# One GpSimd subtraction for each weight tile instead of four

## The chip, the core and the metric

The kernel runs on one core of a Trainium2 chip. The metric is the device time of one execution in microseconds (us). Three executions of the kernel before took 1775.25, 1775.81 and 1778.91 us; the median is 1775.81 us.

## What is computed

Two transformer blocks in float32, on 256 tokens of width 1024. The first has three kinds of attention (softmax with forget gates, a gated delta rule, stick breaking), gates that mix them, cross attention over 256 memory tokens, and a feed-forward part with a short convolution. The second has a retention mixer with a convolution and a mixture of 64 experts. Cut to what the change touches, everything ahead of the experts is products of this form:

```python
h = rmsnorm(x, norm_mix[l])
... = split_projection(h @ w_in[l])
mixed = (g[..., 0, :] * (ya @ w_oa[l]) + g[..., 1, :] * (yb @ w_ob[l]) + g[..., 2, :] * (yc @ w_oc[l]))
x = x + mixed @ w_out[l]
u = causal_dwconv(h @ w_up, conv_w) + conv_b
a, b = jnp.split(u, 2, axis=-1)
return (jax.nn.silu(a) * b) @ w_down
```

## The kernel before

**Weights as units.** All dense weights are cut into 101 units of 128 partitions x 2048 float32 columns (1 MB each), listed in `UNITS` in the order in which TensorE (PE) uses them. A product in float32 is made of three products in the rounded type fp32r: each factor is split into a high part (the value rounded to fp32r) and a low part (what the rounding left). `product` issues the three matmuls: high x high (L282), high weight x low input (L283), low weight x high input (L284). A unit is 16 chunks of such triples, 48 matmuls with 256 columns.

**The pipeline of one unit** goes over four engines, each with its own list of instructions written out by hand and held in order by semaphores:

1. SyncE (SP) starts the DMA of unit n into one of five places of the ring `w_raw`, once PE has finished unit n-5.
2. ScalarE (ACT) writes the high part `w_high` (L872, function `ahead`), one instruction on 128x2048. The ring `w_high` has three places, so ACT first waits until PE has finished unit n-3. These calls stand at fixed points between ACT's other work.
3. GpSimd (POOL) waits for `w_high` and subtracts: `w_low = w_raw - w_high`, written over the raw data. This is all that POOL does in the kernel, apart from four tiny fills at the start.
4. PE waits in `parts` (L277) for the semaphore `w_low`, and then runs the unit's 48 matmuls.

**The inputs** are split in the same way on the fly. VectorE (DVE) makes them: the norms in `normalise` (reciprocal at L1323, scaling at L1336, low part at L1333), and `split` (high part at L1345, low part at L1346) for `yb`, `mixed`, `act` and `cat`. Where PE needs such an input next, it waits for DVE. DVE also scales the normalised heads: L1398 and L1400 for the delta rule, L1431 for the forget-gate attention, L1613 for the memory attention. L1449 masks the matrix of each level of the triangular solver.

**The feed-forward part** goes in 11 pairs. For a pair, PE runs two `up` units and then one `down` unit; `down(j)` needs the activations 2j and 2j+1 in that order, each as f_act (L1658), act_high (L1345) and act_low (L1346) from DVE. DVE computes activation c only after the convolution taps (L1648) of up unit c+1.

**The experts** come after the dense part. Their weights (384 MB) stream from HBM, and POOL has nothing to do there.

Of the kernel before, what the change touches and what calls it, by code (L numbers as in the profile page):

```python
# [14 lines left out]
ALU = mybir.AluOpType  # L15
ACT = mybir.ActivationFunctionType
F32 = mybir.dt.float32
# [24 lines left out]
UNIT = 2048  # L42
RAW = 5
HIGH = 3
LOW_PARTS = 4

# [28 lines left out]
ORDER = {name: n for n, name in enumerate(UNITS)}  # L77


def program(nc, c1_in, c2_in, sm_in, rb_in, x_in, mem_in, dense_in, rows_w_in, router_w_in, experts_in, out):  # L80
    with ExitStack() as ctx:
        sems = {}

        def sem(name):
            if name not in sems:
                sems[name] = ctx.enter_context(nc.semaphore(name))
            return sems[name]
# [18 lines left out]
        def rounded(name, at, *shape):  # L106

            return placed(name, at, shape, F32R)

        def carve(stage, at, *parts):  # L110

            tensors = {}
            for name, *shape in parts:
                tensors[name] = placed(f"{stage}_{name}", at, shape)
                at += int(np.prod(shape))
            return tensors, at
# [6 lines left out]
        raw = carve("w", RING, ("raw", RAW, UNIT))[0]["raw"]  # L123
        w_low = rounded("w_low", RING, RAW, UNIT)
# [119 lines left out]
        def place(name):  # L244

            return (ORDER[name] - LAST - 1) % RAW
# [5 lines left out]
        def high(name):  # L252
            return w_high[:, ORDER[name] % HIGH, :]

        def low(name):
            return w_low[:, place(name), :]
# [15 lines left out]
        def _(pe):  # L272
            mm = nc.tensor.matmul

            def parts(name, kc):

                pe.wait_ge(sem("w_low"), LOW_PARTS * (ORDER[name] + 1))  # L277
                return [v.rearrange("p (k n) -> p k n", k=kc) for v in (high(name), low(name))]

            def product(ps, w, src, start, stop, **kw):  # L280
# [18 lines left out]
            def unit(name, src=HI, ready=None, order=range(DC)):  # L299

                w, seen = parts(name, DC), [0]
                ps = half(proj.fill(pe, name))
                for i in range(2):
                    for k in order:
                        chunk_ready(ready, k, seen)
                        last = product(ps[:, i, :], chunk_of(w, k, slice(i * P, (i + 1) * P)), chunk_of(src, k, slice(None)),
                                       k == order[0], k == order[-1])
                proj.filled(last, name)
                done[name] = proj.full(name)

            def unit_tok(name, src=HI):

                w = parts(name, DC)
                ps = half(proj.fill(pe, name))
                for t in range(TT):
                    for k in range(DC):
                        last = product(ps[:, t, :], chunk_of(src, k, slice(t * P, (t + 1) * P)), chunk_of(w, k, slice(None)),
                                       k == 0, k == DC - 1)
                proj.filled(last, name)
                done[name] = proj.full(name)  # L320

            def unit_o(tile, u, src, ready):

                name = f"{tile}_{u // 2}"
                w, seen = parts(name, H), [0]
                ps = half(proj.fill(pe, f"{tile}{u}"))
                for i in range(2):
                    n = 2 * (u % 2) + i
                    for k in range(H):
                        chunk_ready((ready, lambda k: k + 1) if u == 0 else None, k, seen)  # L330
                        last = product(ps[:, i, :], chunk_of(w, k, slice(n * P, (n + 1) * P)), chunk_of(src, k, slice(None)),
                                       k == 0, k == H - 1)
                proj.filled(last, f"{tile}{u}")
                done[name] = proj.full(f"{tile}{u}")
# [440 lines left out]
            with pe.Fori(0, n_iter) as i:  # L775
# [13 lines left out]
                for j in range(GROUP):  # L789
                    q = i * GROUP + (j + 1)  # L790
# [1086 lines left out]
        @block.gpsimd  # L1877
        def _(pool):

            for n, name in enumerate(UNITS):  # L1880
                pool.wait_ge(sem("w_high"), n + 1)
                for q in range(LOW_PARTS):
                    c = slice(q * UNIT // LOW_PARTS, (q + 1) * UNIT // LOW_PARTS)
                    nc.gpsimd.tensor_tensor(low(name)[:, c], raw[:, place(name), c], high(name)[:, c].bitcast(F32),  # L1884
                                            ALU.subtract).then_inc(sem("w_low"), 1)


        @block.sync
# [216 lines left out]
```

## Time and profile before

The profiled execution took 1775.25 us; its span from the first to the last instruction is 1773.5 us.

| engine | busy us | share of the span | instructions |
|---|---|---|---|
| PE matmul | 1359.8 | 77% | 13670 |
| DVE | 539.3 | 30% | 892 |
| ACT | 481.0 | 27% | 783 |
| POOL | 535.1 | 30% | 408 |

The page's slices show two stages:

```
PE   6998899888799997988856575657565766566655
POOL 5765145777389995771000000000000000000000
DMA  6432023444255553457699999999999999999995
```

Each digit is the busy share of one fortieth of the span, in tenths. In the first 19 slices or so PE is busy nearly all the time: the dense part. After it the DMA engines are full: the experts. POOL works in the first stage alone, where its share has to be read: 535 us of some 840.

### The profile page before, as it was taken

The page shows a single profiled execution, that of the slowest core. Times are in us where ns is not written, and L with a number is a line of the kernel's source. Part 1 is how long each engine was busy: PE and PEld are TensorE (multiplying, and loading weights), DVE is VectorE, ACT ScalarE, POOL GpSimd, SP SyncE. Part 2 cuts the span into 40 slices and gives each one's busy share as a digit, 9 for nine tenths or more (in the row PEclk, how much of TensorE's full clock was granted, in tenths as well). Part 3 has the DMA queues.
Part 4 walks back from the last instruction along what each step waited for, and adds up shares of the span by engine and source line. Part 5 has one row for each costly group of instructions (what it writes and reads, how often), then busy time and mean ns, then how long its engine had stood idle before and what let it go on. Part 6 is the DMA issues. An engine that isn't in the chain of part 4 may idle for free.

```text
span 1773.5 us, 31470 instructions
## 1 busy us (share of the span) xinstructions
PE 1359.8 (77%) x13670; PEld 1069.8 (60%) x13670; DVE 539.3 (30%) x892; ACT 481.0 (27%) x783; POOL 535.1 (30%) x408
## 2 busy tenths in 40 slices
PE   6998899888799997988856575657565766566655
PEld 5998799888699997977533343334233433333333
DVE  4374523757555664373201010101010101010102
ACT  4764366336454444442100000000000000000001
POOL 5765145777389995771000000000000000000000
PEclk9999999999999998988988888889888988798888
DMA  6432023444255553457699999999999999999995
GB/s 270 167 126 99 25 96 118 145 166 140 75 205 190 181 179 116 149 216 323 268 432 431 431 434 428 434 429 432 431 428 434 429 433 429 431 432 427 434 429 228
DMA packets 34775, 517.29 MB, mean 292 GB/s; under 512 B 3858, under 2 KB 3986, under 8 KB 4882
## 3 DMA queue, kind: packets, MB, share of 16 engines
q1 hardware_dynamic: 34706, 516.32, 71.5%
q8 instruction: 50, 0.82, 0.2%
q14 instruction: 19, 0.16, 0.0%
HBM read 515.25 MB, written 1.05 MB: 291 GB/s over the span
## 4 chain that ended last, share of the span: by engine, by line
PE 42%; DMA 39%; DVE 12%; ACT 4%; issue 2%; POOL 1%; SPq 0%; DVEq 0%; ACTq 0%
DMA e_gu<-experts 39%; PE psum L771 11%; PE psum L282 8%; PE psum L283 8%; PE psum L284 8%; DVE all_sq L1323 3%; ACT w_high L872 1%; PE psum L488 1%; PE psum L341 1%; DVE m_mem L1336 1%; PE psum L472 1%; POOL w_low L1884 1%; PE psum L807 0%; DVE m_sq L1323 0%; DVE m_sq_q L1323 0%
## 5 line engine op out<-in xcount | busy, mean ns | idle before, releaser
L1884 POOL TENSOR_TENSOR w_low<-w_raw,w_high 128x512 fp32r<-128x512 f32 x404 | 534.9, 1358 | 273.6 <-ACT w_high L872 273.6
L771 PE MATMUL psum<-e_gu,x_xt 128*32 128x256 f32 x4096 | 297.1, 454 | 247.2 <-DMA e_gu<-experts 231.5
L771 PEld LDWEIGHTS psum<-e_gu,x_xt 128*32 128x32 f32 x4096 | 146.8, 130 | 389.4 <-DMA e_gu<-experts 254.7
L282 PE MATMUL psum<-h_high,w_high 128*128 128x256 f32 x1024 | 297.1, 290 | 23.7 <-DVE h_low L1333 22.8
L283 PE MATMUL psum<-h_low,w_high 128*128 128x256 f32 x1024 | 292.4, 286 | 0.0
L284 PE MATMUL psum<-h_high,w_low 128*128 128x256 f32 x1024 | 292.1, 285 | 0.0
L872 ACT ACTIVATE w_high<-w_raw 128x2048 fp32r<-128x2048 f32 x101 | 193.1, 1914 | 79.2 <-PE psum L284 68.8
L282 PEld LDWEIGHTS psum<-h_high,w_high 128*128 128x128 f32 x1024 | 197.9, 193 | 26.4 <-POOL w_low L1884 14.8
L283 PEld LDWEIGHTS psum<-h_low,w_high 128*128 128x128 f32 x1024 | 198.2, 194 | 0.5 <-issue 0.2
L284 PEld LDWEIGHTS psum<-h_high,w_low 128*128 128x128 f32 x1024 | 197.9, 193 | 0.0
L1859 DVE COPY x_yb<-psum 128x256 f32<-128x256 f32 x64 | 27.2, 425 | 425.8 <-PE psum L807 425.8
L807 PE MATMUL psum<-e_dn,x_actT 128*32 128x256 f32 x2048 | 123.8, 382 | 28.8 <-ACT x_actT L1299 28.8
L1295 ACT ACTIVATE x_sil<-psum 128x128 f32<-128x128 f32 x64 | 17.9, 279 | 447.7 <-PE psum L771 447.7
L1857 DVE TENSOR_TENSOR x_act<-x_sil,psum 128x128 f32<-128x128 f32 x64 | 18.3, 285 | 352.5 <-ACT x_sil L1295 352.5
L1297 ACT ACTIVATE x_scat<-psum 128x256 f32<-128x256 f32 x64 | 24.6, 384 | 301.3 <-PE psum L797 299.5
L807 PEld LDWEIGHTS psum<-e_dn,x_actT 128*32 128x32 f32 x2048 | 60.0, 109 | 75.5 <-ACT x_actT L1299 42.5
L813 PE MATMUL psum<-x_scat,x_yb 32*128 32x256 f32 x1024 | 73.3, 400 | 35.0 <-DVE x_yb L1859 35.0
L813 PEld LDWEIGHTS psum<-x_scat,x_yb 32*128 32x128 f32 x1024 | 46.2, 184 | 67.2 <-DVE x_yb L1859 65.8
L1323 DVE RECIPROCAL all_sq<-all_sq 128x256 f32<-128x256 f32 (+1 forms) x27 | 53.6, 1984 | 62.9 <-ACTq L851 59.5
L780 PE MATMUL psum<-x_s,x_htok 128*128 128x128 f32 x512 | 63.0, 283 | 2.7 <-DVE x_s L1808 2.7
L780 PEld LDWEIGHTS psum<-x_s,x_htok 128*128 128x128 f32 x512 | 60.0, 196 | 7.8 <-issue 5.0
L1648 DVE SCALAR_TENSOR_TENSOR f_y<-psum,all_sm,f_y 128x255 f32<-128x255 f32 (+1 forms) x88 | 38.3, 476 | 57.5 <-ACT f_y L1184 56.7
(403 smaller groups left out, 1953.4 us busy)
## 6 DMA issues: line engine op xcount, KB each, us to landing
e_gu<-experts SPq DMA_DIRECT2D x64, 4096.0 KB, 23.9
e_dn<-experts SPq DMA_DIRECT2D x64, 2048.0 KB, 25.2
w_raw<-dense SPq DMA_DIRECT2D x101, 1024.0 KB, 4.8
all_c<-c SPq DMA_DIRECT2D x1, 2099.5 KB, 15.7
r_c<-c SPq DMA_DIRECT2D x1, 1344.0 KB, 5.8
all_x<-x_t SPq DMA_DIRECT2D x1, 1024.0 KB, 4.9
m_mem<-mem_t SPq DMA_DIRECT2D x1, 1024.0 KB, 4.7
out_t<-all_h SPq DMA_DIRECT2D x4, 256.0 KB, 2.6
```

The source lines that it names most:

```text
L282: mm(ps, w[0], src[0], start=start, stop=False, **kw)
L283: mm(ps, w[0], src[1], start=False, stop=False, **kw)
L284: return mm(ps, w[1], src[0], start=False, stop=stop, **kw)
L771: last = mm(half(psum[32 * s:32 * s + 32, GU_BANK[j % 2], 0:256], P), X["xt"][:, k, CAP * j:CAP * (j + 1)], expert_gu[PLACE[j]][:, k, :, s ...
L780: last = mm(psum[:, 4 + c // 4, (c % 4) * P:(c % 4 + 1) * P], X["htok"][:, t, c * P:(c + 1) * P], X["s"][:, t, :], start=(t == 0), stop=(t ...
L807: last = mm(psum[32 * s:32 * s + 32, 7, 0:256], X["actT"][:, CAP * c:CAP * (c + 1)], expert_dn[PLACE[j]][:, c, s * T:(s + 1) * T], start=( ...
L813: last = mm(psum[:, s, d * T:(d + 1) * T], X["yb"][32 * s:32 * s + 32, d * P:(d + 1) * P], X["scat"][32 * s:32 * s + 32, :], start=False, ...
L872: ac(high(w), raw[:, place(w), :], ACT.Copy).then_inc(sem("w_high"), 1)
L1323: link(V.reciprocal(rs, rs))
L1648: last = V.scalar_tensor_tensor(o, ps[:, g, 0:T - s], S_("ffn_conv", 3 * ch + 2 - s), o, ALU.mult, ALU.add)
L1859: V.tensor_copy(X["yb"], psum[:, 7, 0:256]).then_inc(sem("e_y"), 1)
L1884: nc.gpsimd.tensor_tensor(low(name)[:, c], raw[:, place(name), c], high(name)[:, c].bitcast(F32), ALU.subtract).then_inc(sem("w_low"), 1)
```

## The change

The constant `LOW_PARTS` goes, and with it the loop that cut the subtraction of one unit into four instructions on 128x512. There is one instruction on 128x2048 for each unit. The semaphore `w_low` now counts units, not quarters; PE waited for all four quarters before, so it waits for the same data as before.

```diff
-LOW_PARTS = 4
@@ parts(name, kc), on PE
-                pe.wait_ge(sem("w_low"), LOW_PARTS * (ORDER[name] + 1))
+                pe.wait_ge(sem("w_low"), ORDER[name] + 1)
@@ the program of POOL
             for n, name in enumerate(UNITS):
                 pool.wait_ge(sem("w_high"), n + 1)
-                for q in range(LOW_PARTS):
-                    c = slice(q * UNIT // LOW_PARTS, (q + 1) * UNIT // LOW_PARTS)
-                    nc.gpsimd.tensor_tensor(low(name)[:, c], raw[:, place(name), c], high(name)[:, c].bitcast(F32),
-                                            ALU.subtract).then_inc(sem("w_low"), 1)
+                nc.gpsimd.tensor_tensor(low(name), raw[:, place(name), :], high(name).bitcast(F32),
+                                        ALU.subtract).then_inc(sem("w_low"), 1)
```

On POOL, the list of instructions before, with its waits, begins like this (the first row is the branch into its part of the program, then come three units):

```order
L1877 UNCONDITIONAL_BRANCH [waits barrier_Pool_Activation_PE_DVE_SP_gather]
L1884 ISA
L1884 TENSOR_TENSOR w_low<-w_raw,w_high 128x512 [waits w_high]
L1884 TENSOR_TENSOR w_low<-w_raw,w_high 128x512 x3
L1884 TENSOR_TENSOR w_low<-w_raw,w_high 128x512 [waits w_high]
L1884 TENSOR_TENSOR w_low<-w_raw,w_high 128x512 x3
L1884 TENSOR_TENSOR w_low<-w_raw,w_high 128x512 [waits w_high]
L1884 TENSOR_TENSOR w_low<-w_raw,w_high 128x512 x3
```

And on POOL as a whole now:

```order
L1876 UNCONDITIONAL_BRANCH [waits barrier_Pool_Activation_PE_DVE_SP_gather]
L1881 ISA
L1881 TENSOR_TENSOR w_low<-w_raw,w_high 128x2048 [waits w_high] x101
```

404 instructions in groups of four became 101, each with a wait of its own. The lists of PE, DVE, ACT and SP keep all their instructions in the same order; only line numbers and the value of PE's wait differ.

## Rows read from the trace of the kernel before

**Rows 1.** The page's costliest groups: POOL's subtraction.
```profile
L1884 POOL TENSOR_TENSOR w_low<-w_raw,w_high 128x512 fp32r<-128x512 f32 x404 | 534.9, 1358 | 273.6 <-ACT w_high L872 273.6
```
**Rows 2.** Waits of PE, 0 to 840 us: us in total, times, longest us.
```profile
PE psum L282 <- DVE h_low L1333: 22.8, 4, 9.2
PE psum L282 <- DVE cat_low L1346: 7.2, 3, 3.7
PE psum L282 <- POOL w_low L1884: 6.1, 2, 5.2
PE psum L282 <- DVE mixed_low L1346: 4.8, 2, 3.8
PE psum L282 <- DVE act_low L1346: 4.8, 2, 3.1
```
**Rows 3.** Busy time by stretch: us, PE, PEld, DVE, ACT, POOL, PEclk, DMA share, GB/s.
```profile
0.00:840.00 840.00, 761.89 (x5770) 731.97 (x5770) 442.30 (x616) 410.70 (x566) 535.06 (x408) 0.95 0.44 157
```
**Rows 4.** POOL's timeline, seven stretches: start us, us, engine, line, op, count, idle before.
```profile
38.34 5.05 POOL L1884 TENSOR_TENSOR w_low<-w_raw,w_high 128x512 fp32r<-128x512 f32 x4 [0.63 <-ACT w_high L872]
...
92.08 10.55 POOL L1884 TENSOR_TENSOR w_low<-w_raw,w_high 128x512 fp32r<-128x512 f32 x8 [2.54 <-ACT w_high L872]
...
141.34 6.98 POOL L1884 TENSOR_TENSOR w_low<-w_raw,w_high 128x512 fp32r<-128x512 f32 x4 [3.94 <-ACT w_high L872]
...
157.91 5.91 POOL L1884 TENSOR_TENSOR w_low<-w_raw,w_high 128x512 fp32r<-128x512 f32 x4 [4.13 <-ACT w_high L872]
...
364.23 12.11 POOL L1884 TENSOR_TENSOR w_low<-w_raw,w_high 128x512 fp32r<-128x512 f32 x8 [0.41 <-ACT w_high L872]
...
432.24 10.52 POOL L1884 TENSOR_TENSOR w_low<-w_raw,w_high 128x512 fp32r<-128x512 f32 x8 [2.87 <-ACT w_high L872]
...
575.26 5.47 POOL L1884 TENSOR_TENSOR w_low<-w_raw,w_high 128x512 fp32r<-128x512 f32 x4 [0.88 <-ACT w_high L872]
```
**Rows 5.** DVE's timeline: the split of yb, beside POOL and alone.
```profile
318.58 1.27 DVE L1345 CAST yb_high<-a_gdn_v 128x256 fp32r<-128x256 f32 x1
...
331.07 0.29 DVE L1345 CAST yb_high<-a_gdn_v 128x256 fp32r<-128x256 f32 x1
331.40 0.43 DVE L1346 TENSOR_TENSOR yb_low<-a_gdn_v,yb_high 128x256 fp32r<-128x256 f32 x1
```
**Rows 6.** DVE's timeline: delta rule's norm, and what opens the solver.
```profile
94.80 1.36 DVE L1398 SCALAR_TENSOR_TENSOR a_gdn_qk<-a_gdn_qk,all_sq 128x256 f32<-128x256 f32 x1
96.08 1.51 DVE L1400 TENSOR_TENSOR a_gdn_qk<-a_gdn_qk,all_sq 128x256 f32<-128x256 f32 x1
97.52 3.34 DVE L1323 RECIPROCAL all_sq<-all_sq 128x512 f32<-128x512 f32 x1
...
139.79 3.45 DVE L1441 TENSOR_TENSOR a_kd<-psum,a_t 128x256 f32<-128x256 f32 x8
143.39 1.58 DVE L1444 TENSOR_TENSOR a_gdn_qk<-a_gdn_qk,a_eg 128x1024 f32<-128x1024 f32 x1
144.89 2.30 DVE L1449 TENSOR_TENSOR all_sq<-a_kd,all_c 128x1024 f32<-128x1024 f32 x1
```
**Rows 7.** DVE's timeline: solver, mixed, memory queries.
```profile
159.67 1.80 DVE L1449 TENSOR_TENSOR all_sq<-a_kd,all_c 128x1024 f32<-128x1024 f32 x1 [0.24 <-DVE a_u L1455]
...
364.71 1.37 DVE L1570 TENSOR_TENSOR a_mixed<-a_tmp,a_tmp 128x512 f32<-128x512 f32 x1
...
372.33 1.63 DVE L1346 TENSOR_TENSOR mixed_low<-a_mixed,mixed_high 128x512 fp32r<-128x512 f32 x1
...
442.10 0.94 DVE L1613 SCALAR_TENSOR_TENSOR m_q<-m_q,m_st,m_sq_q 128x256 f32<-128x256 f32 x1
```
**Rows 8.** Timeline of DVE and ACT in one feed-forward pair.
```profile
575.59 1.23 DVE L1658 TENSOR_TENSOR f_act<-f_sa,f_y 128x256 f32<-128x256 f32 x1 [0.32 <-ACT f_sa L1191]
...
578.95 1.91 ACT L872 ACTIVATE w_high<-w_raw 128x2048 fp32r<-128x2048 f32 x1
```
**Rows 9.** PE's timeline: the second half of a down unit begins.
```profile
580.68 0.28 PE L282 MATMUL psum<-act_high,w_high 128*128 128x256 f32 x1
```

## The prediction

> **What bounds the kernel now.** I read the slices first, then the waits of PE ahead of the experts, and then the timelines of POOL and DVE side by side. The slices split the run in two: from about 840 us on the DMA engines are full and POOL is idle, so the change can move this stage only as a whole, by the time at which the dense part ends. In the dense part PE is busy for 762 of 840 us [rows 3]: it sets the pace, and what counts is the time in which PE waits. PE's waits name POOL twice, 6.1 us in all, and DVE far oftener: 22.8 us for h_low, 7.2 for cat_low, 4.8 for mixed_low, 4.8 for act_low [rows 2]. POOL has slack of its own: a unit takes it 5.05 us in the steady stretch, then it idles 0.63 us until ACT has the next high part [rows 4]. Its 534.9 us [rows 1] aren't on the path.
>
> What matters is how POOL and DVE meet. The same CAST on 128x256 takes DVE 1.27 us at 318.58, while POOL runs, and 0.29 us at 331.07, when POOL is idle [rows 5]. The excess, 0.98 us, is close to one POOL instruction of 1.26 us (a quarter of 5.05), and POOL's groups stretch in return, 6.98 us for four instructions at 141.34 against 5.05 [rows 4]. So a DVE instruction on SBUF data waits until the running POOL instruction ends, runs, and the next POOL instruction waits for it: they take turns. Instructions that read PSUM are exempt: L1441 needs 0.43 us each (3.45 for 8) at 139.79 with POOL running from 141.34, and so is the reciprocal, 3.34 us at 97.52 [rows 4, 6]. The Trainium skill has this as a rule (SBUF — State Buffer, "SBUF: two separate sides"): the port pair that VectorE and GpSimd share is an exclusive lock, held for the whole instruction, and the loser blocks fully. By that rule the trace agrees at a size of 512 columns, and at 2048 the wait would be as long as the larger instruction.
>
> **The change part by part.** *POOL's time.* 404 instructions become 101; three fixed costs go for each unit. The trace doesn't show a POOL instruction on 2048 columns. From above, nothing saved: 5.05 us. From below: ACT's instruction on 2048 takes 1.91 us [rows 8], and DVE's 0.29 us for 256 columns [rows 5] is an upper bound of what is fixed in it; three times that off 5.05 gives 4.2. I take 4.5 us, with a fixed part of about 0.18, near the middle. The Trainium skill has a measured price (GPSIMD Engine Reference, "Performance versus the Vector engine"): 4497 ns for an add of two float32 tensors at 2048. With that the working below stays as it is.
>
> *What it gains.* Only where PE waits for POOL itself: two waits [rows 2], half a microsecond each, 1.0 us, and against that the first norm ends some 0.6 us later by the same turns as below. Together −0.4 us.
>
> *What it costs.* The longest wait of DVE for POOL grows from 1.26 to 4.5 us. Where a unit is met by four or more DVE instructions in a row, nothing is lost: they waited for each quarter before and now wait once for the whole (the norms at L1336, most of the 22.8 us on h_low, come out even). Where few DVE instructions with reciprocals or table work between them meet unit after unit, each now pays a whole unit. I worked the places through in which DVE is what PE waits for, with POOL's starts as they are and units of 4.5 us:
>
> - Delta rule's norm. POOL's unit from 92.08 now ends at 96.58. L1398, asked at 94.80, runs to 97.0; the second unit is ready by then and goes first, to 101.5; only then L1400, to 101.9. Before it ended at 97.6. The next two heads meet no POOL (0.42 us instead of 0.6 and 1.5), so of the +4.3, +3.3 us stay [rows 4, 6].
> - Forget-gate norm, L1431 eight times with a reciprocal before each, and then L1444 and L1449, on which the first level of the solver waits. At fixed starts four of the eight meet a fresh unit, and the end comes 8.5 us later; but the 3.3 us above move the phases, and PE is then waiting and no longer frees new units. I take +6, between 0 and 8.5.
> - Solver, L1449: asked at 159.67 with a unit begun at 157.91, it runs from 162.4 to 163.6 instead of ending at 161.47: +2.2; a second one of the kind +0.9. Together +3.1 us [rows 4, 7].
> - mixed. Asked at 364.71, the first instruction waits for 368.7; the next unit slips in at 369.4 and holds the CAST until 373.9; low part at 375.0, and with no POOL left the second chain of four ends at 377.5, before at 373.96: +3.5 us [rows 4, 7].
> - Memory queries, L1613 six times between reciprocals, from 428 to 443 us, beside four units, two of them in a row from 432.24: with waits for the ends of units at 436.7, 441.7 and 448.1 the second query is ready at 450.8 instead of 443.04. Some of it comes back while PE stands still: +6 us [rows 4, 7].
> - cat and the last down unit: chains of product, CAST and low part with units coming in between, as in mixed. PE's waits there are 7.2 and 4.8 us [rows 2]. I price each at 3, a little under mixed: +6 us.
> - Feed-forward pairs, ten of them alike. f_act is asked at 575.59, the unit runs from 575.26 to 579.76, f_act to 580.2, CAST to 580.5, act_low to 580.95. PE wants it at 580.68, so it waits 0.3 us: +3 us for ten [rows 4, 8, 9]. The next unit's high part is ready at 580.86 [rows 8], and act_low is asked at 580.53: it gets through 0.3 us ahead of POOL.
>
> The sum is 3.3 + 6 + 3.1 + 3.5 + 6 + 6 + 3 − 0.4 = 30.5 us. Against the profiled execution, 1775.25 us, that is 1805.8; the median of the runs is 0.56 us higher, which I leave out. As every phase is uncertain and a lost turn can also be won, I round down to 1804 us. POOL's work is less afterwards, and that buys nothing: it isn't waited for.
>
> **The rivals.**
>
> *Tipped pairs.* If a unit takes 4.87 us or more, CAST in the pair ends after 580.86 and the next unit goes ahead of act_low. PE then waits from 580.68 until some 585.7, about 5 us for each of ten pairs: 50 − 3 more, about 1853 us. For it: the margin is 0.3 us, and 5.05 us is the upper bound. Against it: 4.87 lies in the top quarter of my bounds.
>
> *Nothing to see.* The longer waits fall where DVE has slack, PE works on units that are ready, and the sum is within 3.5 us: about 1776. For it: PE has up to three units ahead. Against it: the waits in rows 2 are those in which PE had nothing ahead, and a later DVE instruction is added to them in full.
>
> *Faster: the lock isn't held for the instruction.* If POOL gives way every few hundred columns within an instruction, or takes turns by a share of the port, then the merge lengthens no wait, and saves three hand-overs for each unit; if it gives way at once, DVE's excess goes as well: 0.94 in L1398, 1.1 in L1400, 1 in a CAST, some 25 us over the chains that PE waits for, down to 1750. For it: the trace has only one size of POOL instruction, so whole instruction and 512-column piece can't be told apart. This decides the sign: pieces below 512 columns make the kernel faster, pieces of 512 leave it the same. Against it: an excess of 0.98 us is what an instruction's length gives, and nothing marks a boundary inside one.
>
> **How the numbers follow.** The forecast, some 5 to 60 us slower, has 0.72; tipped pairs 0.10; nothing to see 0.10; faster 0.08. What a measurement of this kernel can tell from no change is 0.2%, 3.6 us. So slower has 0.82, the same 0.10, faster 0.08. The range has to take in no change, as tipped pairs and faster are left out with 0.18: from 1773 to 1840. The forecast's own range is 1782 to 1835.
>
> **What would show it.** POOL's group has 101 instructions of about 4.5 us; 4.87 or more with act_low at 4 to 6 us would be the tipped pairs. CASTs on 128x256 that meet POOL show up to 4.8 us instead of 1.27. PE's waits on DVE's act_low gain ten entries of 0.3 us; those before L472, L615 and for mixed_low and cat_low grow by 3 to 9 us, and the waits for h_low stay. The experts' stage keeps its length. The forecast is wrong if DVE's waits for POOL stay near 1.3 us, or if they grow and PE's waits don't.

## The result, and the profile after

The merged subtraction made the kernel slower: the median of its four runs is 1819.6 us (1818.0 to 1821.5) against 1775.8 us, a ratio of 1.024 with an interval of 1.0227 to 1.0251. The forecast was 1804 us, with a range of 1773 to 1840. The direction and the place are as forecast; the steps had been added up to 30.5 us, so some 13 us of the 44 were not in the sum.

Four rows and the slices from the page of the profile after, in their order (line numbers are one to three lower than before; in the third row a digit is the clock that TensorE was granted, in tenths of full speed):

```profile
span 1818.5 us, 31166 instructions
...
POOL 5653114565358775663000000000000000000000
PEclk8988899989989999998789888898889888898878
...
L1881 POOL TENSOR_TENSOR w_low<-w_raw,w_high 128x2048 fp32r<-128x2048 f32 x101 | 466.5, 4623 | 384.0 <-ACT w_high L871 383.9
...
L1657 DVE TENSOR_TENSOR f_act<-f_sa,f_y 128x256 f32<-128x256 f32 x22 | 80.6, 3662 | 8.2 <-ACT f_sa L1190 4.5
```

The slices of the clock on the page before:

```profile
PEclk9999999999999998988988888889888988798888
```

POOL is busy for 68 us less than in [rows 1], and that bought next to nothing, since it was hardly waited for. One f_act on 128x256 now takes 3.66 us in the mean. In the first 16 slices the clock's row has one 8 before and six after. That is the row that my prediction hadn't read.

The waits of PE in the dense part, 0 to 890 us, after; columns as in [rows 2]:

```profile
PE psum L281 <- DVE h_low L1332: 22.5, 4, 9.2
PE psum L281 <- DVE cat_low L1345: 10.8, 3, 9.8
PE psum L471 <- issue: 9.8, 4, 5.0
PE psum L471 <- DVE all_sq L1448: 9.7, 1, 9.7
...
PE psum L281 <- DVE act_low L1345: 8.7, 12, 4.4
PE psum L614 <- DVE m_q L1612: 8.0, 1, 8.0
PE psum L281 <- DVE mixed_low L1345: 7.4, 2, 6.6
PE psum L281 <- POOL w_low L1881: 5.6, 2, 5.2
```

Against [rows 2] h_low is unchanged (22.8 to 22.5), POOL itself gives back half a microsecond, and the rest grows: cat_low from 7.2 to 10.8, act_low from 2 entries to 12, mixed_low from 4.8 to 7.4. The first level of the solver (all_sq) had cost 1.5 us and the memory queries (m_q) 1.8 in two entries; now they cost 9.7 and 8.0.

Busy time by stretch, after (columns as in [rows 3]): the dense part, the stretch from the forget-gate norm to the solver's first level, and the rest of the solver:

```profile
0.00:884.00 884.00, 776.77 (x5771) 743.77 (x5773) 500.27 (x616) 411.08 (x567) 466.68 (x105) 0.92 0.42 150
119.00:169.50 50.50, 37.38 (x259) 36.03 (x260) 35.84 (x27) 26.11 (x53) 22.81 (x5) 0.83 0.21 74
169.50:257.60 88.10, 75.09 (x509) 68.39 (x508) 41.66 (x66) 28.33 (x72) 13.53 (x3) 0.88 0.11 37
```

The last two stretches before:

```profile
119.00:156.00 37.00, 34.95 (x259) 33.19 (x260) 26.72 (x27) 23.18 (x51) 26.32 (x20) 0.95 0.29 102
156.00:234.00 78.00, 69.32 (x511) 63.63 (x510) 35.61 (x66) 28.53 (x72) 16.81 (x12) 0.96 0.13 43
```

Here the reader finds the budget. In the dense part PE was not busy for 840 − 761.9 = 78.1 us before [rows 3] and for 884 − 776.8 = 107.2 us after: 29.1 us more. The other 14.9 us are PE busy for longer on the same matmuls, at a mean clock of 0.92 instead of 0.95. Of TensorE's two levels, 2.4 and 1.2 GHz, the lower is 0.5 on this scale, so 0.95 means a tenth of the time at 1.2 GHz and 0.92 about a sixth.

Not all of the 14.9 us can be the clock. These are nine of the feed-forward pairs, before and after, at full clock in both:

```profile
515.62:668.97 153.35, 153.25 (x1296) 153.06 (x1294) 98.99 (x127) 74.00 (x82) 143.23 (x109) 1.00 0.55 186
...
550.13:707.33 157.20, 155.62 (x1296) 153.60 (x1294) 118.99 (x127) 73.97 (x83) 126.18 (x28) 1.00 0.53 181
```

PE's busy time grows by 2.4 us here too. Matmuls overlap, with a start every 0.12 us and 0.28 us for each, and around a wait this overlap is lost: the first matmul after it takes 0.39 us and the next starts 0.23 us later. The profile counts that part of a wait as busy. It leaves at most 12.5 us to the clock. In the solver the stage grew by 10.1 us, of which 4.3 are waits and 5.8 are PE busy for longer (clock 0.88 instead of 0.96).

DVE's timeline, after, at the places that the prediction worked through; compare [rows 6 to 8]:

```profile
94.75 2.19 DVE L1397 SCALAR_TENSOR_TENSOR a_gdn_qk<-a_gdn_qk,all_sq 128x256 f32<-128x256 f32 x1
96.86 4.81 DVE L1399 TENSOR_TENSOR a_gdn_qk<-a_gdn_qk,all_sq 128x256 f32<-128x256 f32 x1
...
153.28 4.61 DVE L1443 TENSOR_TENSOR a_gdn_qk<-a_gdn_qk,a_eg 128x1024 f32<-128x1024 f32 x1
157.81 1.21 DVE L1448 TENSOR_TENSOR all_sq<-a_kd,all_c 128x1024 f32<-128x1024 f32 x1
...
173.09 3.81 DVE L1448 TENSOR_TENSOR all_sq<-a_kd,all_c 128x1024 f32<-128x1024 f32 x1 [0.24 <-DVE a_u L1454]
...
593.92 4.58 DVE L1657 TENSOR_TENSOR f_act<-f_sa,f_y 128x256 f32<-128x256 f32 x1 [0.32 <-ACT f_sa L1190]
598.53 0.29 DVE L1344 CAST act_high<-f_act 128x256 fp32r<-128x256 f32 x1
598.86 0.43 DVE L1345 TENSOR_TENSOR act_low<-f_act,act_high 128x256 fp32r<-128x256 f32 x1
```

POOL's timeline, after, beside them:

```profile
92.03 4.62 POOL L1881 TENSOR_TENSOR w_low<-w_raw,w_high 128x2048 fp32r<-128x2048 f32 x1 [3.37 <-ACT w_high L871]
96.81 4.58 POOL L1881 TENSOR_TENSOR w_low<-w_raw,w_high 128x2048 fp32r<-128x2048 f32 x1 [0.15 <-ACT w_high L871]
...
171.32 4.50 POOL L1881 TENSOR_TENSOR w_low<-w_raw,w_high 128x2048 fp32r<-128x2048 f32 x1 [14.51 <-ACT w_high L871]
...
593.60 4.62 POOL L1881 TENSOR_TENSOR w_low<-w_raw,w_high 128x2048 fp32r<-128x2048 f32 x1 [1.66 <-ACT w_high L871]
599.28 4.62 POOL L1881 TENSOR_TENSOR w_low<-w_raw,w_high 128x2048 fp32r<-128x2048 f32 x1 [1.06 <-ACT w_high L871]
```

L1397, asked at 94.75, ends at 96.94, just after POOL's unit has ended at 96.65. L1399, asked at 96.86, waits out the second unit, to 101.39, and ends at 101.67. The turns are those of the prediction. In the pair f_act, asked at 593.92, ends at 598.50, again just after the unit that began at 593.60; CAST follows, and act_low, asked at 598.86, gets in ahead of the next unit, which comes at 599.28.

### The profile page after: what moved, and what is told of

Its sections match the earlier page's. It is cut to its first block, busy times and chain, and to the rows that moved or that the text cites. A ratio compares the mean times of both kernels' runs of the same rounds, so it can differ in the third digit from the quotient of the medians.

```text
span 1818.5 us, 31166 instructions
## 1 busy us (share of the span) xinstructions
PE 1376.0 (76%) x13669; PEld 1083.1 (60%) x13670; DVE 597.4 (33%) x892; ACT 480.7 (26%) x783; POOL 466.7 (26%) x105
## 4 chain that ended last, share of the span: by engine, by line
DMA 38%; PE 37%; DVE 17%; ACT 4%; issue 2%; POOL 1%; SPq 0%; DVEq 0%; ACTq 0%
DMA e_gu<-experts 38%; PE psum L770 10%; PE psum L281 6%; PE psum L282 6%; PE psum L283 6%; DVE f_act L1657 3%; DVE all_sq L1322 3%; ACT w_high L871 1%; DVE f_y L1647 1%; PE psum L340 1%; PE psum L471 1%; DVE m_mem L1335 1%; DVE r_qraw L1730 1%; PE psum L487 1%; DVE act_low L1345 1%
## 5 line engine op out<-in xcount | busy, mean ns | idle before, releaser
L1881 POOL TENSOR_TENSOR w_low<-w_raw,w_high 128x2048 fp32r<-128x2048 f32 x101 | 466.5, 4623 | 384.0 <-ACT w_high L871 383.9
L281 PE MATMUL psum<-h_high,w_high 128*128 128x256 f32 x1024 | 297.5, 291 | 23.0 <-DVE h_low L1332 22.5
L1657 DVE TENSOR_TENSOR f_act<-f_sa,f_y 128x256 f32<-128x256 f32 x22 | 80.6, 3662 | 8.2 <-ACT f_sa L1190 4.5
```

What stands on the lines that cost most here:

```text
L281: mm(ps, w[0], src[0], start=start, stop=False, **kw)
L1657: link(V.tensor_tensor(F["act"][:, c % 2, :], F["sa"][:, c % 3, :], F["y"][:, c % 3, 1, :], ALU.mult))
L1881: nc.gpsimd.tensor_tensor(low(name), raw[:, place(name), :], high(name).bitcast(F32), ALU.subtract).then_inc(sem("w_low"), 1)
```

## The experiments

Three explanations of the 44 us stood against each other. A: DVE waits for whole POOL instructions, and these are now 4.5 us long. B: it is the number of instructions or of signals on `w_low`, by some way of counting or handing over that I don't see. C, beside A: after longer waits PE is granted the lower clock for more of its time, and this makes up the part that A doesn't. Ratios are against the kernel before on the same chip.

**Two instructions for each unit.**

```diff
-LOW_PARTS = 4
+LOW_PARTS = 2
```

> Two instructions on 128x1024 for each weight unit. Theory A (VectorE waits for the end of the running GpSimd instruction): one takes about 2.34 us (fixed 0.18 us and 2.116 ns a column, from 4.51 us at 2048 and 1.26 us at 512), so VectorE's longest wait lies a third of the way from 1.26 to 4.51 us, and the time rises by 8 to 22 us, centre 1790 us; the CAST of act_high that meets GpSimd takes up to 2.6 us. Theory B (the port is shared in pieces, the loss comes from something the merge does once, such as the single signal): the time is that of four parts or that of one part, 1776 or 1820 us.

Measured: 1794.9 us, ratio 1.0093 (1.0076 to 1.011). The CASTs on 128x256 of the feed-forward part (shortest, median and longest in ns, then where they lie) and POOL's group:

```profile
L1345 DVE CAST act_high<-f_act x22: 2312/2382/2389, 512.7 to 685.4; 128x256 fp32r<-128x256 f32 x22
...
L1884 POOL TENSOR_TENSOR w_low<-w_raw,w_high 128x1024 fp32r<-128x1024 f32 x202 | 493.9, 2469 | 329.4 <-ACT w_high L872 329.4
```

A CAST of 0.29 us takes 2.38 us beside instructions of about 2.3 us, as it takes 1.27 us beside those of 1.26 us [rows 5]. The loss lies between those of four and of one instruction, as A has it.

**Eight instructions for each unit.**

```diff
-LOW_PARTS = 4
+LOW_PARTS = 8
```

> Eight instructions on 128x256 for each weight unit. Theory A: VectorE's waits shrink to about 0.72 us and the chains of norms, solver and mixed win 5 to 8 us, but a unit costs GpSimd 8 x (0.18 + 0.54) = 5.75 us against TensorE's pace of 5.68 us, and each VectorE instruction that slips in between adds its own length to it, so GpSimd becomes the bound of the feed-forward pairs: 17.04 us a pair grow to about 19, and the whole ends at 1785 to 1805 us, centre 1795 us. If the number of pieces cost nothing, it would be faster than four parts, about 1769 us.

Measured: 1795.3 us, ratio 1.0111 (1.0079 to 1.0144). The number fits, the reason that I had given doesn't. Ahead of the feed-forward part this kernel was 5 to 7 us ahead of the one before, as A has it for shorter instructions, and most of the pairs kept their 17.04 us. It lost its time in three jumps of 9 to 10 us. One of them, in DVE's timeline:

```profile
518.55 11.91 DVE L1658 TENSOR_TENSOR f_act<-f_sa,f_y 128x256 f32<-128x256 f32 x1 [0.25 <-ACT f_sa L1191]
```

in POOL's timeline at that time:

```profile
514.96 15.22 POOL L1884 TENSOR_TENSOR w_low<-w_raw,w_high 128x256 fp32r<-128x256 f32 x22
```

in the waits of PE:

```profile
PE psum L282 <- DVE act_low L1346: 23.7, 3, 8.2
```

and the CASTs of the pairs:

```profile
L1345 DVE CAST act_high<-f_act x22: 293/710/717, 498.0 to 691.4; 128x256 fp32r<-128x256 f32 x22
```

Most CASTs wait 0.42 us, less than one instruction of 0.69 us. But one f_act, asked at 518.55, waited until POOL's row ended at 530.18, 11.6 us, while POOL ran instruction after instruction with no gap (22 in 15.22 us, 0.69 each): here no turns are taken. The other two jumps are the same, f_act at 596.13 for 12.52 us and at 674.46 for 12.56. The same wait also struck at mixed (L1570 at 342.13, 11.74 us) and in the norm of the memory (L1336 at 404.44, 7.26 us). Each of the five ended when POOL ran out of work. The 15 other f_act that met POOL waited for one or two instructions. What decides, these runs don't tell. The phase may count as well as the length: the three f_act that were held out had been asked 0.10 to 0.17 us into a POOL instruction, the 15 others 0.18 us or later; but L1336 and L1570 were asked at 0.63 and 0.66.

**The merged kernel with PE kept busy ahead of the solver's waits.** Extra matmuls, 60, 30 and 16 of them at the levels 0, 1 and 3 of the first solver pass, whose result is overwritten:

```diff
                     ps = aux.fill(pe, f"x{lv}{t}")
+                    for _ in range({0: 60, 1: 30, 3: 16}.get(lv, 0) if t == 0 else 0):
+                        mm(ps[:, 0:T], h_high[:, 0, 0:P], h_high[:, 1, :], start=True, stop=True)
                     pe.wait_ge(sem("gdn_lm"), lv + 1)
```

> The changed kernel with 60, 30 and 16 additional fp32r matmuls on TensorE ahead of its waits for L1448 at solver levels 0, 1 and 3, written into the PSUM bank that the following real matmuls overwrite (about 0.12 us each at full clock). They compute nothing that is used. Theory C (part of the loss is TensorE's granted clock, which is at its lower level more of the time after long waits): the stretch from the first solver level to the end of the solver shortens by 3 to 8 us in spite of the added work, to 1812 to 1817 us. Rival (the whole loss is waiting for VectorE): the waits are only filled, the time is 1819 to 1822 us.

Measured: 1812.6 us, ratio 1.0186 (1.0169 to 1.0203); the merged kernel has 1.024 (1.0227 to 1.0251), and the intervals don't meet. The solver's stretch:

```profile
171.20:254.10 82.90, 75.06 (x557) 68.56 (x556) 41.84 (x66) 28.54 (x72) 13.70 (x3) 0.96 0.12 40
```

With 48 matmuls more, the stretch is 5.2 us shorter than the 88.10 of the merged kernel, and the clock is back at 0.96. PE is busy for 75.06 us with them and for 75.09 without, so its own matmuls got back what they had lost. That shows C for the solver. Of the gain, 7.7 us between the two traces, 3.5 stand at the solver's end (a delay of 20.2 us against the kernel before instead of 23.7). Another 2.5 came by 367.74, where nothing was changed; there the clock was 0.97 instead of 0.94, and why it was, no run shows.

**Merged in the first part only, and in the rest only.** One instruction for units 0 to 22 and four for the others, and the other way round. The number becomes a list, here the first kernel's (the second has 4 up to unit 22 and then 1), the wait a sum over it, and the loop runs over `LOW_PARTS[n]`:

```diff
-LOW_PARTS = 4
+LOW_PARTS = [1 if n <= 22 else 4 for n in range(len(UNITS))]
-                pe.wait_ge(sem("w_low"), LOW_PARTS * (ORDER[name] + 1))
+                pe.wait_ge(sem("w_low"), sum(LOW_PARTS[:ORDER[name] + 1]))
```

> One instruction for each of the first 23 weight units (through the end of the triangular solver), four for the 78 later ones. Theory A with stages that add up: the loss is what the changed kernel had collected when the solver ended, 23.7 us, so 1799 us, within 3; the feed-forward pairs keep 17.04 us. Rival (stages do not add up, as phases shift): anything between 1785 and 1810 us.

> The counterpart: four instructions for each of the first 23 weight units, one for each of the 78 later ones. If the stages add up, the loss is the rest of the 44 us, 1.8 us short of what the later stages showed in the changed kernel's trace: 18 to 21 us, 1795 us (mixed +3.5, memory queries +6.8, feed-forward pairs +4, last down unit +2.6, cat +1.2 and 1 to 3 us after it). If merging only hurts through something it does once, it would show the whole 44 us or nothing.

Measured: 1800.6 us, 1.0125 (1.0108 to 1.0142), and 1797.2 us, 1.0098 (1.0073 to 1.0123). That is 22.2 and 17.4 us; their sum of 39.6 is close to the whole, 42.6 by its ratio. In the first kernel the delay stands at 23.5 us after the solver and at 24 to the end. In the second PE's waits are those of the merged kernel wherever the units are merged:

```profile
PE psum L282 <- DVE cat_low L1346: 10.8, 3, 9.8
...
PE psum L282 <- DVE act_low L1346: 8.8, 12, 4.4
PE psum L615 <- DVE m_q L1613: 8.0, 1, 8.0
PE psum L282 <- DVE mixed_low L1346: 7.4, 2, 6.6
```

The second was expected to lose 18 to 21 us and lost a little less. So a delay isn't caught up in the later stages, and within some 3 us the two halves add up.

**Four instructions, one signal.** The kernel before, with the signal on the last quarter alone:

```diff
-                pe.wait_ge(sem("w_low"), LOW_PARTS * (ORDER[name] + 1))
+                pe.wait_ge(sem("w_low"), ORDER[name] + 1)
...
-                    nc.gpsimd.tensor_tensor(low(name)[:, c], raw[:, place(name), c], high(name)[:, c].bitcast(F32),
-                                            ALU.subtract).then_inc(sem("w_low"), 1)
+                    last = nc.gpsimd.tensor_tensor(low(name)[:, c], raw[:, place(name), c], high(name)[:, c].bitcast(F32),
+                                                   ALU.subtract)
+                last.then_inc(sem("w_low"), 1)
```

> Four instructions on 128x512 for each weight unit as before, but only the last of the four signals w_low, so TensorE's wait is that of the changed kernel. Theory A: neither the signal nor the wait matters, the time is that of the kernel before, within 2 us. Theory B (the loss comes from the single signal per unit): up to 1820 us.

Measured: 1779.3 us, 0.9995 (0.9981 to 1.0009). Three quarters of the signals are gone and nothing moves. The signals' part of B falls. Its other part, the count of instructions, had fallen with the first two kernels: two for each unit and eight both lose some 17 us against four.

**Eight instructions where few DVE instructions meet POOL, four elsewhere.** Eight for units 12 to 22, 37 to 49 and from 81 on, with the sum in the wait as above:

```diff
-LOW_PARTS = 4
+LOW_PARTS = [8 if 12 <= n <= 22 or 37 <= n <= 49 or n >= 81 else 4 for n in range(len(UNITS))]
```

> Eight instructions on 128x256 for the weight units that GpSimd prepares beside VectorE's chains (units 12 to 22, 37 to 49 and 81 to 100 in order), four for the others, feed-forward pairs among them. Theory A: it keeps the 5 us that eight parts had won at the start of the feed-forward part and doesn't pay for the pairs, so 2 to 8 us less than the kernel before, about 1771 us. It is no faster if the eight-part units of the last stretch make GpSimd late for TensorE there.

Measured: 1766.5 us, 0.9915 (0.9897 to 0.9933). This beats both kernels, and the one before by 14 us, where 2 to 8 were expected. The profiled execution was one of 1776.1 us, above the others of its kernel, so I read places from it and not totals. It was 6.8 us ahead of the kernel before after the solver and 5.0 when mixed began, and lost 5.9 at one place, in DVE's timeline

```profile
359.68 11.43 DVE L1570 TENSOR_TENSOR a_mixed<-a_tmp,a_tmp 128x512 f32<-128x512 f32 x1
```

beside this stretch of POOL:

```profile
357.45 13.12 POOL L1884 TENSOR_TENSOR w_low<-w_raw,w_high 128x256 fp32r<-128x256 f32 x19
```

It is the same wait as in the pairs, and again beside 128x256. The norm of the memory was held out here too (L1336 at 412.97, 7.26 us).

**Fill in the kernel before.** 10, 22, 18 and 10 extra matmuls at the levels 0, 1, 3 and 5:

```diff
+                    for _ in range({0: 10, 1: 22, 3: 18, 5: 10}.get(lv, 0) if t == 0 else 0):
+                        mm(ps[:, 0:T], h_high[:, 0, 0:P], h_high[:, 1, :], start=True, stop=True)
```

> The kernel before with 10, 22, 18 and 10 additional fp32r matmuls (unused results) ahead of TensorE's waits for L1449 at solver levels 0, 1, 3 and 5. Theory C (the lower clock after waits costs time in the solver too): 0 to 3 us less than before. Rival: the added matmuls only fill waits or lengthen them, 0 to 2 us more.

Measured: 1777.0 us, 0.9975 (0.9963 to 0.9987). The gain is 4 us by the ratio, where 0 to 3 were expected. In its trace the solver ends 1.5 us earlier, at a clock of 0.98 instead of 0.96; where the rest comes from isn't shown.

**Four instructions again for the units at mixed, without and with the fill.** Eight for units 12 to 36 and from 81 on, four elsewhere; then the same with the last fill:

```diff
-LOW_PARTS = 4
+LOW_PARTS = [8 if 12 <= n <= 36 or n >= 81 else 4 for n in range(len(UNITS))]
```

> Eight instructions for weight units 12 to 36 and 81 to 100, four for units 0 to 11, and for 37 to 80, where the staged kernel with eight parts had let VectorE's first instruction of the mixed chain wait 11.4 us through 16 GpSimd instructions. Theory A with that exception: the 5 to 7 us won ahead of mixed stay, mixed keeps its 4.8 us of waits, the last stretch wins 4 to 5 us again: 10 to 16 us less than the kernel before, a ratio of 0.991 to 0.994. If the long wait is chance and comes elsewhere too, the ratio is 0.995 to 1.

> The same with 10, 22, 18 and 10 additional matmuls (unused results) ahead of TensorE's waits at solver levels 0, 1, 3 and 5. Theory C: their gain of some 0.25% in the kernel before is had here as well, partly, as the waits are shorter: 0 to 4 us less than without them, a ratio of 0.989 to 0.993. Rival: no gain or a loss of up to 2 us, as added matmuls lengthen the shorter waits.

Measured: 1765.4 us, 0.9917 (0.9901 to 0.9934), and 1763.2 us, 0.9899 (0.9882 to 0.9917). The second is the fastest kernel of the study, 1.0% below the one before; that the fill adds 2 us to the staging isn't certain, as the intervals overlap. The first one's dense part:

```profile
0.00:830.00 830.00, 758.67 (x5778) 729.47 (x5778) 439.51 (x623) 411.89 (x568) 563.49 (x588) 0.96 0.45 160
```

PE isn't busy for 71.3 us here, against 78.1 before [rows 3], and its work takes 758.7 us instead of 761.9. POOL is busy for 28 us more: again its total says nothing.

The long wait at mixed had not gone, though. It is in DVE's timeline of this kernel, with POOL's timeline at its end (L1570 takes 0.69 us alone):

```profile
341.00 11.20 DVE L1570 TENSOR_TENSOR a_mixed<-a_tmp,a_tmp 128x512 f32<-128x512 f32 x1
...
346.61 5.04 POOL L1884 TENSOR_TENSOR w_low<-w_raw,w_high 128x512 fp32r<-128x512 f32 x4
```

DVE asked beside instructions on 128x256 of the units up to 36 and was held out over nine of them, and then over four on 128x512 as well, until POOL had nothing more to do at 351.65. The kernel with the fill shows the same (11.18 us at 340.69). It struck while PE had other work: PE's waits for mixed_low are 2.9 us here, 4.8 in the kernel before and 10.0 in the first staged kernel. So this staging is faster without having removed the cause.

## Why the prediction was right, and where it was not

To size the steps I took the start of each of ACT's 101 instructions on a unit in both traces. How much later the n-th one starts is the delay collected so far.

| step | put at, us | measured, us |
|---|---|---|
| POOL and PE gain | −0.4 | −0.05 |
| delta rule's norm | +3.3 | +2.9 |
| forget-gate norm and first level | +6 (worked out as 8.5) | +9.0 |
| solver | +3.1 | +11.8 |
| mixed | +3.5 | +3.5 |
| memory queries | +6 | +6.8 |
| ten pairs | +3 | +4.0 |
| last down unit | +3 | +2.6 |
| cat | +3 | +1.2 |

The first row is +0.37 us at the start of the trace and −0.42 after it. The rows add up to 41.8; the delay after cat is 42.4, of which 0.6 came between these places.

Between the starts of the same ACT instructions, PE's waits alone grew by 10.6 us up to the solver (put at 8.9), 4.3 in it (3.1), 2.6 at mixed (3.5), 5.1 at the memory queries (6), 1.5 in nine of the ten pairs (2.7), 2.3 in the last down unit (3) and 3.4 at cat (3). So the waits were right stage by stage to within 2 us; that their sum came out within 1.4 us owes something to misses of both signs.

**What held.** POOL's instruction was taken at 4.5 us and takes 4.50 when DVE doesn't meet it. By the Trainium skill (GPSIMD Engine Reference, "Performance versus the Vector engine") an add of this size takes 4497 ns: the trace agrees. DVE waits for the whole of it, at each length: 0.42 us beside 128x256, 0.98 beside 128x512, 2.1 beside 128x1024 (these three from the CAST of 0.29 us), up to 4.4 beside 128x2048 (f_act, whose longest took 4.73 us). This is the rule of the Trainium skill (SBUF — State Buffer, "SBUF: two separate sides") that the prediction built on. The waits decide against the rival in which POOL gives way within an instruction, which needed waits that stay near 1.3 us. What one instruction does holds; over a row of short ones DVE can wait for much longer (below). The tipped pairs didn't come: the act_low that PE waits for was asked at 598.86, and the next unit's high part was ready at 599.21, a margin of 0.35 us where the prediction had 0.3. Two of the 22 act_low, at 639.48 and 691.88, were caught and took 4.87 us each, but both were the other one of their pair, for which PE had slack: the pairs lost 0.4 us each with them or without. The norms on h_low are even, POOL's saving is worth nothing, and the experts' stage keeps its length: its first matmul starts at 850.3 us before and at 895.3 after, and the span grew by the same 45.0.

**The step that failed: PE's speed.** The sum counts only the time in which PE waits, and takes its work to run as before. Of waits it forecast 30.5 us, and 29.1 came. The other 14.9 us are PE's own matmuls taking longer, 2.4 of them at the edges of the pairs' waits and up to 12.5 at a lower granted clock. The clearest place is the solver, put at 3.1 us and measured at 11.8: 4.3 us of waits, 5.8 us of slower work in the stage, and 1.7 us between the first level and the stage's start. Ahead of it PE waits for 9.7 us for the first level, and the stretch around that wait has a clock of 0.83 where it had 0.95. The filled kernel shows that this is the cause here: with something to do in the waits PE runs at 0.96 again, and with 48 matmuls more the stretch is the shorter one. In the other stages the cause was not tested; there it rests on the granted clock of each stretch (0.85 instead of 0.95 at mixed, 0.91 instead of 1.00 at the memory queries).

**Terms mis-sized.** The forget-gate term was worked out as 8.5 us at fixed phases and marked down to 6, because PE's waiting would move the phases in my favour; the measured 9.0 shows that the mark-down had no ground. Each pair costs 0.4 us and not 0.3. In a pair it is also f_act that waits for POOL, and no CAST: the 22 CASTs take 0.294 us. The prediction's own working says so, while its list of signs spoke of CASTs up to 4.8 us; that sign was wrong for the pairs (at mixed one CAST did take 4.60 us). The term for cat was 3 and measured 1.2. The stretch with it, before and after:

```profile
767.34:801.84 34.50, 26.96 (x188) 25.40 (x187) 28.43 (x31) 10.77 (x9) 22.69 (x16) 0.80 0.68 260
...
808.53:844.28 35.75, 24.82 (x188) 23.70 (x187) 31.26 (x32) 10.75 (x8) 18.27 (x4) 0.86 0.62 234
```

PE's waits grow by 3.4 us, as put, but its 188 matmuls take 2.1 us less, as the clock is the higher one here for more of the time. No step of the prediction had that; the small loss at cat is luck.

**What is left open.** From cat to the experts' first matmul the delay grows from 42.4 to 45.0 us. Before and after:

```profile
801.84:850.30 48.46, 39.21 (x261) 36.42 (x259) 19.11 (x69) 12.79 (x22) 5.06 (x4) 0.86 0.65 271
...
844.28:895.30 51.02, 42.22 (x258) 39.06 (x257) 19.13 (x69) 12.78 (x22) 4.62 (x1) 0.77 0.64 269
```

PE's waits are no longer here, and its work takes 3.0 us more at a clock of 0.77 instead of 0.86. Whether the merge brings that about is open: the trace of the kernel before with the fill, in which nothing is changed here, also loses 2.7 us after cat.

## What to carry to other kernels

When an instruction of GpSimd is made longer or shorter, count the VectorE instructions on SBUF that meet it and on which the bottleneck engine waits: each of those costs up to the length of one GpSimd instruction, and GpSimd's own total is no guide (68 us less made this kernel 44 us slower, 28 us more made it 15 us faster). Choose the size by stage. And when a change adds waits to TensorE, look at its granted clock by stage too: here 29.1 us more of waits came with 14.9 us more of work, of which up to 12.5 are the lower clock.

## What the runs showed of the hardware

- An instruction of POOL on float32 takes 0.69, 1.26 and 4.50 us at 256, 512 and 2048 columns, so some 0.18 us fixed and 2.11 ns for each column (4.50 − 1.26 = 3.24 us for 1536 columns; at 256 columns that gives 0.72 us, a little over the measured 0.69).
- I hadn't expected that a DVE instruction on SBUF can be kept waiting over many POOL instructions: 11.6 us over some 16 of 128x256 back to back (from 518.55 to the end of POOL's row at 530.18, 0.69 us each). It was seen nine times in the four kernels that have such instructions, at f_act, at mixed and in the norm of the memory, and each time it lasted until POOL stopped. It always began beside 128x256, but twice it ran on over four of 128x512. In the kernels with 512 columns and more alone it was not seen. Whether the short instruction or the phase at which DVE asks starts it was not tried.
- PE can lose more by a wait than the wait itself: 88.1 us for the solver with idle waits, 82.9 us with the same waits filled by work that is thrown away.
